# A two-layer decoder block in fp32: late columns of 192, high and low parts in one matmul, and a smaller matrix memory

## The chip, the cores and the metric

The kernel runs on all eight cores of one Trainium2 chip. Time is device time of the slowest core in microseconds (us). Every core computes the output of 64 of the 512 tokens (`OWN = 64`) and reads all the weights that it needs itself; the cores exchange nothing. A core's tokens are shifted to the right end of its 512 slots, so the tokens that it owns are always the last 64 slots, with the 128 slots of the attention window before them (`SEEN = 192`).

## The reference, cut to what matters

Two blocks follow each other. The change lies in the first layer of the second block, an mLSTM mixer, whose result goes through a residual and the rest of the network:

```
q, k, v, o, ig, fg = split(x @ w_in)             # 4 heads, DK = 128, DV = 256, x is 512 x 1024
log_i = soft_cap(ig + b_ig); log_f = log_sigmoid(soft_cap(fg + b_fg))
# per head, stabilised, causal in t:
s   = (q @ k.T) * exp(cumulated log_f + log_i - m_t)
h   = s @ v / max(|sum(s)|, exp(-m_t))
h   = (h - mean(h)) * rsqrt(var(h) + 1e-5) * head_g
mix = (sigmoid(o) * h) @ w_out
x   = layer_norm(alpha * x + mix)
```

Only the last layer's window reaches back, so q, o and h are needed for late tokens alone; k and v are needed for all 512.

## The kernel before, in words

**Products.** A product in fp32 is made of three TensorE matmuls on fp32r operands: W_hi by A_hi, W_lo by A_hi, W_hi by A_lo, where hi is the rounded value and lo the rest. Activations lie as `A[feature, chunk, token]`, eight chunks of 128 features. A phase (`qk2`, `o2`) goes through output tiles of 128 features; a tile takes 8 chunks x 3 matmuls into one PSUM bank of 512 columns, of which the banks 0 to 3 take turns. V blocks (`v2a`, `v2b`, four each, `value_product`, L851 to L853) have the tokens as outputs: a block is 24 matmuls of 512 columns into four banks, one a token tile.

**Weights.** SP fetches raw blocks (`W_raw`, two buffers); POOL splits each (a HOLD of one element, L711; `W_hi`, L712; `W_lo`, L714) into one of four slots, which come free when TensorE's tile four before is done. In fixed order, `early` and `grouped` only unroll loops.

**Late columns.** `columns` gives a phase's columns. The first four tiles of qk2 (q, a head each) and all eight of o2 compute `LATE`, the last 256 slots, with the three matmuls on 256 columns; tiles 4 to 7 of qk2 (k) have all 512. The first three tiles of qk2 are woven (`weave`, L777, L778, with `low_products`, L758): chunk by chunk, as the chunks of A come in. ACT copies a finished tile out of its bank (L2124 into MQK; L2138, a sigmoid, into O2), and the bank is free by that copy (`sums_read`).

**Decays.** DVE makes running sums and maxima of the gates in `ROWS`, splits them into three bf16 parts (`PARTS_B`, L2499 to L2504) and counts `m_rows`. TensorE turns the rows into columns at the end of qk2 (`memory_columns`, L1148; ACT puts them into MCOL, L1894, and their exponentials, L1895). `spread_maxima(h)` (L1162, L1164) spreads a head's row over 128 partitions by a matmul with a selection matrix; ACT makes the decays `DEC` of it. Heads 0 and 1 are spread before v2a, 2 and 3 behind its block 1.

**Matrix memory.** `matrix_memory` goes head by head: `scores` (L1176, k by q, fp32, two passes a matmul; the four key tiles see 256, 256, 256 and 128 late columns, 896 in all), DVE multiplies them by the decays (`weights`, L2511), `weigh` (L1187) multiplies by V with a column of ones beside it, for the late token tiles 2 and 3: eight outputs of 257 columns. `norm_scales` on DVE works out mean, variance and scale of a head's two outputs, ACT normalises them (L1924), TensorE turns them back (`turn_memory(f)`, L1208, two transposes of 128 x 128 for each of 8 half heads f), and DVE mixes them with O2 and the gain (`mix`, L2544). Scores of the next head stand ahead of a head's weighing on TensorE; f = 0 to 3 are turned ahead of the last head's weighing, 4 and 5 behind it, 6 and 7 behind `back block 0` of out2.

**out2.** Residuals (L1296, L1290), then `own_blocks` for the 64 own tokens (L1260: an output's four 512-column groups go in pairs to the two column halves of the array, 64 columns each) and `back_blocks` (L1245) for the 128 before.

Every engine goes through a fixed list of instructions, and waits on semaphores where it needs another's result. Nothing is planned at run time.

Of the kernel before, what the change touches and what calls it, by code (L numbers as in the profile page):

```python
# [62 lines left out]
LATE = slice(T // 2, T)  # L63
LATE_TILES = (2, 3)
MEMORY_FROM = {j: max(j * P, T // 2) for j in range(NT)}
MEMORY_AT = {0: 0, 1: 2 * P, 2: 4 * P, 3: 6 * P}
MEMORY = 7 * P
# [162 lines left out]
def build(nc, x, weights, gate_weights, wide_weights, constants, params, positions, ple_in, bias_rows, out):  # L230
    with ExitStack() as ctx:
# [11 lines left out]
        A_hi = sb("A_hi", [P, KD, T], F32R, first)  # L243
        A_lo = sb("A_lo", [P, KD, T], F32R, first)
# [13 lines left out]
        HOLD, HOLD_ACT = sb("HOLD", [1, 1 + W_SLOTS]), sb("HOLD_ACT", [1, 32])  # L258
# [43 lines left out]
        with ExitStack() as part:  # L302
            MQK = sb("MQK", [P, 8, T], F32, part)
            V2 = sb("V2", [P, NT, M_HEADS, M_DV + 1], F32, part)
            with ExitStack() as sub:
                X1_hi, X1_lo = sb("X1_hi", [P, T], F32R, sub), sb("X1_lo", [P, T], F32R, sub)
            O2 = sb("O2", [P, 8, T // 2], F32, part)
            MCOL = sb("MCOL", [P, NT, 2, M_HEADS], F32, part)
            DEC = sb("DEC", [P, M_HEADS, MEMORY], F32, part)
            STATS = SQ[:, 0, 0:M_HEADS * NT * 6].rearrange("p (h i c) -> p h i c", h=M_HEADS, i=NT)  # L310
            AGGR = SQ[:, 1, 0:M_HEADS * NT * 2].rearrange("p (h i c) -> p h i c", h=M_HEADS, i=NT)
# [136 lines left out]
        m_scaled = sem("m_scaled")  # L448
        late_gates = sem("late_gates")
# [79 lines left out]
        TURNED_BANK = [0, 1, 2, 6, 7, 3, 4, 5]
# [2444 lines left out]
```

## Time and profile before

| | us |
|---|---|
| median of three runs | 766.72 (765.6 to 767.17) |
| profiled execution | 767.61 |
| its span, on the slowest core (5) | 765.3 |
| spans of the eight cores | 759.1 to 765.3 |
| PE busy | 741.8 |
| DVE, ACT, POOL busy | 361.2, 302.5, 237.7 |

The profile is of one execution. Times in it count from the start of core 5's span. "PE" is TensorE's matmuls, "PEld" its weight loads. A matmul's duration in the timeline is from start to end; matmuls overlap, so the spacing of their starts is what one costs. The clock is a share of full speed. The stretches that the change touches: the weave of qk2 (288.9 to 298.8), the rest of qk2 (to 324.6), v2a and v2b (330.3 to 376.3), o2 (376.3 to 399.55), the matrix memory (to 419.15), out2 (from there).

### The profile page before, as it was taken

To read this page: it belongs to the slowest core of one execution; us is meant where nothing else is said; L and a number is where in the kernel's file an instruction comes from. 1 tells how busy PE (TensorE), PEld (TensorE's weight loads), DVE (VectorE), ACT (ScalarE), POOL (GpSimd) and SP (SyncE) were. 2 spreads that over 40 slices of the span, in tenths; PEclk is the share of its full clock that TensorE was granted. 3 is DMA by queue.
4 is the path that set the end of the run, shared out by engine and by line. 5 is a ranking of instruction groups with operands and counts; after the bars stand their busy time and mean duration, and the time that the engine had idled before them with its cause. 6 is when DMAs were issued, how large, how long until landed. Compare 5 with 4: busy or idle time off the path is not lost.

```text
span 765.3 us, 9624 instructions; the slowest of 8 cores (759.1 to 765.3 us)
## 1 busy us (share of the span) xinstructions
PE 741.8 (97%) x3800; PEld 514.4 (67%) x3800; DVE 361.2 (47%) x503; ACT 302.5 (40%) x565; POOL 237.7 (31%) x194
## 2 busy tenths in 40 slices
PE   6999999999999999979999999999999999989996
PEld 4888888766877887868898666666666464623332
DVE  3374877156468215910006687664556663320002
ACT  4113252266588005132212476664555672211101
POOL 3877557610334665966772000000000000000000
PEclk7999999999999999989999999999999999899999
DMA  8432232210011222332369666655666859599993
GB/s 233 180 131 84 84 108 85 102 39 2 29 56 62 83 90 76 110 111 83 104 221 332 197 232 231 202 213 215 220 221 220 259 191 316 175 343 322 344 347 135
DMA packets 24418, 129.84 MB, mean 170 GB/s; under 512 B 3971, under 2 KB 4659, under 8 KB 12979
## 3 DMA queue, kind: packets, MB, share of 16 engines
q1 hardware_dynamic: 23552, 127.00, 48.5%
q10 hardware_dynamic: 822, 2.23, 1.0%
q8 instruction: 30, 0.49, 0.3%
q14 instruction: 14, 0.11, 0.1%
HBM read 128.91 MB, written 0.26 MB: 169 GB/s over the span
## 4 chain that ended last, share of the span: by engine, by line
PE 89%; DVE 5%; ACT 4%; DMA 1%; issue 0%; SPq 0%; DVEq 0%
PE PS L1260 20%; PE PS L1245 15%; PE PS L811 5%; PE PS L813 5%; PE PS L812 5%; PE PS L851 3%; PE PS L853 3%; PE PS L852 3%; PE PS L939 2%; PE PS L1187 2%; DMA X<-in_x 1%; PE PS L937 1%; PE PS L938 1%; PE PS L989 1%; PE PS L974 1%; PE PS L1012 1%
## 5 line engine op out<-in xcount | busy, mean ns | idle before, releaser
L714 POOL TENSOR_TENSOR W_lo<-W_raw,W_hi 128x1024 fp32r<-128x1024 f32 x61 | 153.4, 2514 | 5.1
L811 PE MATMUL PS<-A_hi,W_hi 128*128 128x512 f32 (+1 forms) x256 | 92.5, 361 | 0.9 <-POOL W_lo L714 0.8
L812 PE MATMUL PS<-A_hi,W_lo 128*128 128x512 f32 (+1 forms) x256 | 92.0, 359 | 0.0
L813 PE MATMUL PS<-A_lo,W_hi 128*128 128x512 f32 (+1 forms) x256 | 92.0, 359 | 0.0
L711 POOL TENSOR_TENSOR HOLD<-HOLD 1x1 f32<-1x1 f32 x61 | 15.7, 257 | 160.1 <-PE PS L1060 63.5
L712 POOL TENSOR_SCALAR W_hi<-W_raw 128x1024 fp32r<-128x1024 f32 x61 | 63.7, 1045 | 0.0
L2564 DVE TENSOR_TENSOR WB_lo<-RING_OWN,WB_hi 128x1024 fp32r<-128x1024 f32 x42 | 50.8, 1223 | 17.3 <-ACT WB_hi L1933 15.1
L811 PEld LDWEIGHTS PS<-A_hi,W_hi 128*128 128x128 f32 x256 | 48.3, 189 | 9.9 <-issue 2.0
L813 PEld LDWEIGHTS PS<-A_lo,W_hi 128*128 128x128 f32 x256 | 48.3, 189 | 7.3
L812 PEld LDWEIGHTS PS<-A_hi,W_lo 128*128 128x128 f32 x256 | 48.4, 189 | 7.1
L1933 ACT ACTIVATE WB_hi<-RING_OWN 128x1024 fp32r<-128x1024 f32 x42 | 43.8, 1043 | 0.0
L2511 DVE SCALAR_TENSOR_TENSOR DEC<-PS,DEC 128x896 f32<-128x896 f32 x4 | 4.4, 1092 | 72.7 <-PE PS L1176 72.7
L851 PE MATMUL PS<-W_hi,A_hi 128*128 128x512 f32 x96 | 38.3, 399 | 0.0
L1260 PE MATMUL PS<-RING_OWN,XT 128*64 128x512 f32 x160 | 37.8, 611 | 0.5 <-issue 0.5
L852 PE MATMUL PS<-W_lo,A_hi 128*128 128x512 f32 x96 | 37.9, 395 | 0.0
L853 PE MATMUL PS<-W_hi,A_lo 128*128 128x512 f32 x96 | 37.8, 394 | 0.0
L2322 DVE RECIPROCAL PS<-MIX 128x512 f32<-128x512 f32 x8 | 26.9, 3356 | 17.4 <-ACT MIX L1721 17.4
L1670 ACT ACTIVATE HOLD_ACT<-HOLD_ACT 1x1 f32<-1x1 f32 x84 | 16.8, 200 | 45.6 <-PE PS L1245 45.5
L2564 DVE TENSOR_TENSOR WB_lo<-RING_LATE,WB_hi 128x1024 fp32r<-128x1024 f32 x24 | 28.8, 1222 | 12.1 <-ACT WB_hi L1933 10.8
L1245 PE MATMUL PS<-WB_hi,XB_hi 128*128 128x512 f32 x96 | 31.6, 410 | 0.6 <-DVE WB_lo L2564 0.6
L1245 PE MATMUL PS<-WB_lo,XB_hi 128*128 128x512 f32 x96 | 30.5, 400 | 0.0
L1245 PE MATMUL PS<-WB_hi,XB_lo 128*128 128x512 f32 x96 | 30.2, 397 | 0.0
(433 smaller groups left out, 1470.3 us busy)
## 6 DMA issues: line engine op xcount, KB each, us to landing
RING_OWN<-in_wide_weights SPq DMA_DIRECT2D x38, 1024.0 KB, 6.8
W_raw<-in_weights SPq DMA_DIRECT2D x61, 512.0 KB, 3.3
RING_LATE<-in_wide_weights SPq DMA_DIRECT2D x21, 1024.0 KB, 9.0
RING_LAST<-in_wide_weights SPq DMA_DIRECT2D x10, 1024.0 KB, 15.6
W_raw<-in_wide_weights SPq DMA_DIRECT2D x7, 1024.0 KB, 7.3
MIXED<-in_wide_weights SPq DMA_DIRECT2D x6, 1024.0 KB, 7.5
RING_MORE<-in_wide_weights SPq DMA_DIRECT2D x6, 1024.0 KB, 13.8
X<-in_x SPq DMA_DIRECT2D x4, 512.0 KB, 10.3
```

Of the source, the lines that this page charges most:

```text
L712: pool.tensor_scalar(W_hi[:, s, :], W_raw[:, r, :], 1.0, 1.0, ALU.mult, ALU.mult).then_inc(w_hi, 1)
L714: pool.tensor_tensor(W_lo[:, s, :], W_raw[:, r, :], W_hi[:, s, :].bitcast(F32), ALU.subtract).then_inc(w_lo, 1)
L811: pe.matmul(PS[:, bank, at], W_hi[:, slot, w], hi[:, kk, at], start=first, stop=False)
L812: pe.matmul(PS[:, bank, at], W_lo[:, slot, w], hi[:, kk, at], start=False, stop=False)
L813: done = pe.matmul(PS[:, bank, at], W_hi[:, slot, w], lo[:, kk, at], start=False, stop=last)
L851: pe.matmul(out, A_hi[:, k, tokens], W_hi[:, slot, w], start=k == 0, stop=False)
L852: pe.matmul(out, A_hi[:, k, tokens], W_lo[:, slot, w], start=False, stop=False)
L853: return pe.matmul(out, A_lo[:, k, tokens], W_hi[:, slot, w], start=False, stop=k == KD - 1)
L1245: done = pe.matmul(PS[:, bank, :], tokens, w[:, at], start=first and n == 0, stop=last and n == 2, skip_group_check=True)
L1260: done = pe.matmul(PS[h * OWN:(h + 1) * OWN, r.banks[2], :], own(k), w[:, h * T:(h + 1) * T], start=first, stop=last, skip_group_check=True)
L1933: act.activation(WB_hi[:, slot, :], raw, ACT.Copy).then_inc(wide_hi, 1)
L2564: dve.tensor_tensor(WB_lo[:, i % W_SLOTS, :], wide_raw(n), WB_hi[:, i % W_SLOTS, :].bitcast(F32), ALU.subtract).then_inc(wide_split, 1)
```

## The change

Late columns become the last 192 slots. `A_hi` and `A_lo` become one tensor `A[feature, chunk, part, token]`, so that one matmul can take the late columns of both parts side by side (384 columns); W_lo by A_hi (192) goes first. The halves of the sum then lie beside each other in a bank, and DVE adds them (`late_sum`) into MQK or O2. ACT waits for that: in qk2 it writes one element so that the count of copies goes on, in o2 it takes the sigmoid in place.

The scores' key tiles see 192, 192, 192 and 128 columns (704). Six outputs stand where eight were: four of tile 3, and for the 64 late columns of tile 2 two outputs that two heads share, each in one half of the columns. They are normalised in two groups of three. Twelve transposes stand where sixteen were; f = 4 to 7 are turned behind back block 0. A mix is two DVE instructions. `memory_columns` has seven small matmuls for eight, and three exponentials on ACT for one.

`spread_maxima` of heads 0 and 1 moves behind block 0 of v2a, and of heads 2 and 3 behind block 2.

The diff, cut to its core (lines with "..." stand for what is left out):

```diff
...
-LATE = slice(T // 2, T)
...
+LATE = slice(T - SEEN, T)
...
+MEMORY_UNITS = [(0, 3), (1, 3), (0, 2), (2, 3), (3, 3), (2, 2)]
...
-        A_hi = sb("A_hi", [P, KD, T], F32R, first)
-        A_lo = sb("A_lo", [P, KD, T], F32R, first)
+        A = sb("A", [P, KD, 2, T], F32R, first)
+        A_hi, A_lo = A[:, :, 0, :], A[:, :, 1, :]
...
+                        if late(i):
+                            done = pe.matmul(late_sums(i), w, both[:, :, LATE], start=False, stop=k == KD - 1,
+                                             skip_group_check=True)
...
+                def late_sums(bank):
+
+                    return PS[:, bank, 0:2 * SEEN].rearrange("p (a t) -> p a t", a=2)
...
+                            if late(i):
+                                pe.matmul(PS[:, i, 0:SEEN], W_lo[:, slot, w], moving[:, LATE], start=k == 0, stop=False,
+                                          skip_group_check=True)
...
-                def weigh(h):
-                    pe.wait_ge(m_w, h + 1)
-                    for i in LATE_TILES:
-                        n = 2 * h + i - LATE_TILES[0]
-                        if n >= 5:
-                            pe.wait_ge(m_normed, n - 4)
-                        for j in range(i + 1):
-                            mm = pe.matmul(memory_out_and_sum(h, i), decayed(h, j, i * P, P), V2[:, j, h, :],
-                                           start=j == 0, stop=j == i)
-                        mm.then_inc(m_weighed, 1)
+                def weigh(n):
+                    head, tile = MEMORY_UNITS[n]
+                    heads = (head,) if tile == NT - 1 else (head, head + 1)
+                    pe.wait_ge(m_w, heads[-1] + 1)
+                    if n >= 4:
+                        pe.wait_ge(m_normed, n - 3)
+                    for j in range(tile + 1):
+                        for h in heads:
+                            rows = slice(0, P) if len(heads) == 1 else slice(h % 2 * OWN, (h % 2 + 1) * OWN)
+                            first = MEMORY_FROM[tile]
+                            mm = pe.matmul(PS[rows, memory_bank(n), 0:M_DV + 1], decayed(h, j, first, (tile + 1) * P - first),
+                                           V2[:, j, h, :], start=j == 0, stop=j == tile, skip_group_check=True)
+                    mm.then_inc(m_weighed, 1)
...
+                scores(1)
+                weigh(0)
+                scores(2)
+                weigh(1)
+                weigh(2)
+                scores(3)
+                weigh(3)
+                pe.wait_ge(m_w, M_HEADS)
+                for f in range(4):
                     turn_memory(f)
+                weigh(4)
+                weigh(5)
...
-                pe.wait_ge(m_normed, 2 * (h + 1))
...
+                pe.wait_ge(m_normed, 3 * (h // 2 + 1))
+                if h % 2 == 0:
+                    pe.transpose(PS[:, TURNED_BANK[f], P:2 * P], H2F[:, h, 2, c * P:c * P + P], const("ident"))
+                pe.transpose(PS[:, TURNED_BANK[f], 0:P], H2F[:, h, 3, c * P:c * P + P], const("ident")).then_inc(m_turned, 1)
...
             def decays_beside(i):
                 if i == 6:
                     memory_columns()
-                if i == 7:
-                    spread_maxima(0)
-                    spread_maxima(1)
 
             def later_decays(b):
-                if b == 1:
-                    spread_maxima(2)
-                    spread_maxima(3)
+                if b in (0, 2):
+                    spread_maxima(b)
+                    spread_maxima(b + 1)
...
+                own_rows = PS[:, 6, NT * M_HEADS:(NT + 1) * M_HEADS].rearrange("p (c h) -> p c h", c=2)
+                act.activation(MAXIMA[:, :, 0:2], own_rows, ACT.Exp, scale=-2.0)
+                for half in range(2):
+                    rows = slice(half * OWN, (half + 1) * OWN)
+                    last = act.activation(MAXIMA[rows, :, 2], PS[rows, 6, (NT + 1) * M_HEADS + half:(NT + 2) * M_HEADS:2], ACT.Exp,
+                                          scale=-2.0)
+                last.then_inc(m_cols, 1)
...
-                    act.activation(MQK[:, 2 * i, LATE], bank[:, LATE], ACT.Copy).then_inc(by_act, 1)
+                    act.wait_ge(late_summed, i + 1)
+                    act.activation(HOLD_ACT[:, 40 + i:41 + i], HOLD_ACT[:, 0:1], ACT.Copy).then_inc(by_act, 1)
...
+                act.wait_ge(late_summed, M_HEADS + i + 1)
+                act.activation(O2[:, i, T // 2 - SEEN:], O2[:, i, T // 2 - SEEN:], ACT.Sigmoid).then_inc(by_act, 1)
...
+            def late_sum(phase, i, out):
+
+                dve.wait_ge(block_done, PLAN[phase].first + i + 1)
+                dve.tensor_reduce(out, PS[:, i % ACC, 0:2 * SEEN].rearrange("p (a t) -> p t a", a=2), mybir.AxisListType.X,
+                                  ALU.add).then_inc(late_summed, 1)
...
+                for i in range(WOVEN):
+                    late_sum("qk2", i, MQK[:, 2 * i, LATE])
...
+                late_sum("qk2", 3, MQK[:, 6, LATE])
...
                 weights(0)
-                for h in range(1, M_HEADS):
-                    weights(h)
-                    norm_scales(h - 1)
+                weights(1)
+                stats(0)
+                weights(2)
+                stats(1)
+                stats(2)
+                variances(0)
+                weights(3)
+                scales(0)
+                stats(3)
                 for f in range(4):
                     mix(f)
                 mixed_lo(0)
                 split_lo(1)
-                norm_scales(M_HEADS - 1)
+                stats(4)
+                stats(5)
+                variances(1)
+                scales(1)
...
+            for i in range(KD):
+                late_sum("o2", i, O2[:, i, T // 2 - SEEN:])
...
```

TensorE from the end of qk2 to the first V blocks. L1148 (L1166, L1167, L1169 after) are the gate columns, L1162 and L1164 (L1183, L1185) the spreads, L851 to L853 (L869 to L871) a V block. Before:

```order
L1148 MATMUL PS<-CONST,ROWS 128x4 [waits m_rows]
L1148 MATMUL PS<-CONST,ROWS 128x4 x7
L1162 MATMUL PS<-PARTS_B,SELECT_B 128x256 [waits m_rows]
L1162 MATMUL PS<-PARTS_B,SELECT_B 128x256
L1164 MATMUL PS<-PAST_B,IDENT_B 128x128 x2
L1162 MATMUL PS<-PARTS_B,SELECT_B 128x256 [waits m_cols]
L1162 MATMUL PS<-PARTS_B,SELECT_B 128x256
L1164 MATMUL PS<-PAST_B,IDENT_B 128x128 x2
L851 MATMUL PS<-W_hi,A_hi 128x512 [waits sums_read_act,w_lo]
```

After:

```order
L1166 MATMUL PS<-CONST,ROWS 128x4 [waits m_rows]
L1166 MATMUL PS<-CONST,ROWS 128x4 x3
L1167 MATMUL PS<-CONST,ROWS 128x4
L1169 MATMUL PS<-CONST,ROWS 64x4 x2
L869 MATMUL PS<-W_hi,A 128x512 [waits sums_read_act,w_lo]
...
L869 MATMUL PS<-W_hi,A 128x512 [waits sums_read_act]
...
L1183 MATMUL PS<-PARTS_B,SELECT_B 128x192 [waits m_rows]
L1183 MATMUL PS<-PARTS_B,SELECT_B 128x192
L1185 MATMUL PS<-PAST_B,IDENT_B 128x64
L1185 MATMUL PS<-PAST_B,IDENT_B 128x128
```

The 24 matmuls of V block 0, with their waits for ACT's copies, now stand ahead of the wait for the second count of `m_rows`.

TensorE in the matrix memory, from the weighing of head 2 (before) or output 2 (after) to the one behind the first transposes. L1176 (L1198) are scores, L1187 (L1212) the weighing, L1208 (L1235, L1236) transposes. Before:

```order
L1176 MATMUL PS<-MQK 128x256 [waits m_w]
L1176 MATMUL PS<-MQK 128x128
L1176 MATMUL PS<-MQK 128x256 x2
L1187 MATMUL PS<-V,DEC 128x257 [waits m_w]
L1187 MATMUL PS<-V,DEC 128x257 x2
L1187 MATMUL PS<-V,DEC 128x257 [waits m_normed]
L1187 MATMUL PS<-V,DEC 128x257 x3
L1208 MATMUL PS<-CONST,MQK 128x128 [waits m_normed,m_w]
L1208 MATMUL PS<-CONST,MQK 128x128
```

After:

```order
L1212 MATMUL PS<-V,DEC 64x257 [waits m_w]
L1212 MATMUL PS<-V,DEC 64x257 x5
L1198 MATMUL PS<-MQK 128x192 [waits m_w]
L1198 MATMUL PS<-MQK 128x192 x2
L1198 MATMUL PS<-MQK 128x128
L1212 MATMUL PS<-V,DEC 128x257 [waits m_w]
L1212 MATMUL PS<-V,DEC 128x257 x3
L1235 MATMUL PS<-CONST,MQK 128x128 [waits m_normed,m_w]
L1236 MATMUL PS<-CONST,MQK 128x128
```

Before, seven matmuls of a head stand between its scores and the transposes, and the transposes wait for the norm of the first head; after, one output of four matmuls stands there, and the transposes wait for the norm of outputs 0 to 2.

## Rows read from the trace of the kernel before

**Rows 1.** The page, busy time of each engine

```profile
PE 741.8 (97%) x3800; PEld 514.4 (67%) x3800; DVE 361.2 (47%) x503; ACT 302.5 (40%) x565; POOL 237.7 (31%) x194
```

**Rows 2.** Core 5 by stretch: us, busy PE PEld DVE ACT POOL, clock, DMA

```profile
287.00:299.00 12.00, 12.00 (x93) 9.57 (x93) 9.17 (x12) 6.31 (x12) 4.06 (x4) 1.00 0.21 78
...
324.50:330.30 5.80, 1.96 (x17) 1.51 (x17) 4.41 (x4) 2.57 (x5) 5.63 (x6) 0.70 0.39 126
...
643.00:652.00 9.00, 7.53 (x47) 6.18 (x43) 2.78 (x9) 0.95 (x3) 0.00 (x0) 0.81 0.82 289
```

**Rows 3.** PE's timeline, v2b into o2 (start, us, engine, line, operation)

```profile
376.08 0.39 PE L853 MATMUL PS<-W_hi,A_lo 128*128 128x512 f32 x1
376.30 0.28 PE L811 MATMUL PS<-A_hi,W_hi 128*128 128x256 f32 x1
376.42 0.28 PE L812 MATMUL PS<-A_hi,W_lo 128*128 128x256 f32 x1
```

**Rows 4.** PE's timeline in the first block's stick-breaking attention

```profile
212.70 0.33 PE L1091 MATMUL PS<-SP_lo,MINUS_R 128*128 128x384 f32 x1
212.87 0.34 PE L1094 MATMUL PS<-SP_lo,MINUS_R 128*128 128x384 f32 x1
```

**Rows 5.** Timelines of POOL and PE, qk2's tile 4

```profile
298.87 0.18 POOL L711 TENSOR_TENSOR HOLD<-HOLD 1x1 f32<-1x1 f32 x1 [7.59 <-PE PS L758]
...
302.67 0.47 PE L811 MATMUL PS<-A_hi,W_hi 128*128 128x512 f32 x1 [0.83 <-POOL W_lo L714]
```

**Rows 6.** Timeline of all engines, end of qk2 and V block 0

```profile
324.62 0.66 PE L1148 MATMUL PS<-CONST,ROWS 4*128 4x4 f32 x8
...
325.32 0.18 ACT L1894 ACTIVATE MCOL<-PS 128x16 f32<-128x16 f32 x1 [5.43 <-PE PS L1148]
...
326.12 2.39 POOL L714 TENSOR_TENSOR W_lo<-W_raw,W_hi 128x1024 fp32r<-128x1024 f32 x1
...
326.50 2.56 DVE L2504 TENSOR_TENSOR PARTS_B<-REST,PARTS_B 4x512 bf16<-4x512 f32 x1
...
327.02 0.60 ACT L2124 ACTIVATE MQK<-PS 128x512 f32<-128x512 f32 x1
...
329.12 0.61 PE L1162 MATMUL PS<-PARTS_B,SELECT_B 68*128 68x256 bf16 x2 [3.84 <-DVE PARTS_B L2504]
...
330.34 0.78 PE L851 MATMUL PS<-W_hi,A_hi 128*128 128x512 f32 x1
...
337.44 0.39 PE L851 MATMUL PS<-W_hi,A_hi 128*128 128x512 f32 x1
```

**Rows 7.** Timelines of POOL and PE, o2's last tile

```profile
392.78 0.18 POOL L711 TENSOR_TENSOR HOLD<-HOLD 1x1 f32<-1x1 f32 x1 [1.26 <-DMA W_raw<-in_weights]
...
396.61 0.36 PE L811 MATMUL PS<-A_hi,W_hi 128*128 128x256 f32 x1
```

**Rows 8.** Timelines of PE, DVE and ACT in the matrix memory and out2

```profile
399.55 3.28 PE L1176 MATMUL PS<-MQK 128*128 128x256 f32 x16
402.67 0.60 PE L1187 MATMUL PS<-V,DEC 128*128 128x257 f32 x2
...
402.87 1.09 DVE L2511 SCALAR_TENSOR_TENSOR DEC<-PS,DEC 128x896 f32<-128x896 f32 x1 [0.43 <-PE PS L1176]
...
408.14 1.02 ACT L1924 ACTIVATE MQK<-PS,SMALL 128x256 f32<-128x256 f32 x2 [0.43 <-DVE SMALL L2539]
...
415.68 3.20 PE L1187 MATMUL PS<-V,DEC 128*128 128x257 f32 x14
418.72 0.60 PE L1208 MATMUL PS<-CONST,MQK 128*128 128x128 f32 x4
...
422.45 3.60 PE L1260 MATMUL PS<-RING_OWN,MIXED 128*64 128x512 f32 x15
```

**Rows 9.** Core 1 in o2: its stretch (columns as in Rows 2)

```profile
394.00:400.00 6.00, 4.56 (x37) 4.33 (x36) 0.00 (x0) 0.65 (x2) 2.52 (x3) 1.00 0.99 306
```

**Rows 10.** Core 1 in o2: PE's timeline

```profile
396.60 0.36 PE L811 MATMUL PS<-A_hi,W_hi 128*128 128x256 f32 x1 [1.44 <-POOL W_lo L714]
```

More of the change, by code:

```diff
@@ L737, in product @@
             def product(phase, hi, lo, ready, ready_at, beside=None, woven=False,
-                        between=None, apart=False, order=range(KD), columns=lambda i: slice(0, T)):
+                        between=None, apart=False, order=range(KD), late=lambda i: False):
                 ph = PLAN[phase]
@@ L809, in tile @@
                             first, last = count + b == 0, count + b * KD == per * KD - 1
[L810 to L813 removed]
+                            if late(i):
+                                pe.matmul(PS[:, bank, 0:SEEN], W_lo[:, slot, w], hi[:, kk, LATE], start=first, stop=False,
+                                          skip_group_check=True)
+                                done = pe.matmul(late_sums(bank), W_hi[:, slot, w], A[:, kk, :, LATE], start=False, stop=last,
+                                                 skip_group_check=True)
+                            else:
+                                pe.matmul(PS[:, bank, :], W_hi[:, slot, w], hi[:, kk, :], start=first, stop=False)
+                                pe.matmul(PS[:, bank, :], W_lo[:, slot, w], hi[:, kk, :], start=False, stop=False)
+                                done = pe.matmul(PS[:, bank, :], W_hi[:, slot, w], lo[:, kk, :], start=False, stop=last)
                         done.then_inc(block_done, 1)
@@ L1162, in spread_maxima @@
                     pe.matmul(PS[:, bank, LATE], SELECT_B[:, h * P:h * P + P], PARTS_B[:, LATE], start=True, stop=True)
-                for t in LATE_TILES:
-                    mm = pe.matmul(PS[:, plain + 1, t * P:t * P + P], IDENT_B[:], PAST_B[:], start=False,
+                for first, last in ((T - SEEN, T - P), (T - P, T)):
+                    mm = pe.matmul(PS[:, plain + 1, first:last], IDENT_B[:], PAST_B[:, first % P:], start=False,
                                    stop=True, skip_group_check=True)
@@ L1191, in matrix_memory @@
[L1191 to L1200 removed]
+                        pe.wait_ge(m_w, h - 1)
+                    else:
+                        pe.wait_ge(by_act, PLAN["o2"].before + KD - 2 + 2 * h)
@@ L1628, in _ @@
             back_blocks("out2", range(0, 1), mixed_back, opened=True)
-            for f in range(KD - 2, KD):
+            for f in range(4, KD):
                 turn_memory(f)
@@ L2510, in weights @@
                     dve.wait_ge(m_dec, h + 1)
[L2511 to L2523 removed]
+                    done = 0
@@ new lines, in weights, with stats @@
+                    for at, width in MEMORY_PARTS:
+                        part = DEC[:, h, done:done + width]
+                        last = dve.scalar_tensor_tensor(out=part, in0=memory_scores(h, at, width), scalar=float(M_DK ** -0.5),
+                                                        in1=part, op0=ALU.mult, op1=ALU.mult)
+                        done += width
+                    last.then_inc(m_w, 1)
+                def stats(n):
+                    den = SMALL[:, 32 + 4 * (n // 3) + n % 3:33 + 4 * (n // 3) + n % 3]
+                    dve.wait_ge(m_weighed, n + 1)
+                    own(dve.tensor_copy(den, memory_sum(n)))
+                    own(dve.bn_stats(STATS[:, n, :], memory_out(n)))
```

191 lines of the change are left out of this document (84 added, 107 removed).

## The prediction

> **What bounds the kernel now.** I read the page first, then busy time and granted clock of the stretches that the diff touches, then the timelines in them with who released whom. By the page [rows 1] TensorE sets the time: PE is busy 741.8 of 765.3 us (97%); DVE, ACT and POOL are far below. Such an average hides who sets the pace in one stretch, so I take the four stretches apart. In the weave of qk2 (287 to 299) PE is busy 12.00 of 12.00 us at clock 1.00 [rows 2]: there fewer columns are less time. Around the end of qk2 (324.5 to 330.3) it is busy 1.96 of 5.80 and the mean clock is 0.70: a stall. In o2 PE has no long gap, but its last tile starts at 396.61, just when POOL's last weights are there: POOL began them at 392.78 after a wait for a DMA [rows 7]. In the memory stage (from 399.55) PE goes from scores to weighing to transposes without a gap [rows 8]. So the change is worth its matmul count in the weave and the memory stage, a removed stall in v2a, and in o2 only what POOL lets through.
>
> The profiled execution took 767.61 us, of which 765.3 are the span; the median of the runs is 766.72. I sum against the profiled execution, and take the 0.9 us between it and the median off at the end.
>
> **Weave (qk2 tiles 0 to 2).** Before, 3 tiles x 8 chunks x 3 = 72 matmuls of 256 columns, one every 0.12 us [rows 3]: 8.64 us. After, 24 of 192 columns (W_lo by A_hi) and 24 of 384 (W_hi by high and low side by side). 384 columns take 0.17 (212.70 to 212.87) [rows 4]. 192 columns don't occur in the trace. Nearest below are 128 columns, four in 0.43 (418.72 to 419.15) [rows 8], 0.11 each, hardly less than 0.12 at 256, so it is not the columns that set this spacing. At columns alone 192 would be 0.09; at half rate they would cost what 384 do, 0.17. I take 0.113, between its neighbours. 24 x (0.113 + 0.17) = 6.79: **-1.85 us** (ends -2.4 and -0.5).
>
> **Tile 3 of qk2.** It shrinks by 8 x (0.36 - 0.283) = 0.6 us and gains nothing: tile 4 waits for POOL, which can start that tile's weights only when the weave frees a buffer (released by PE at 298.87; PE goes on at 302.67 after 0.83 idle) [rows 5]. These 3.8 us move with the weave's end, so PE's wait grows to 1.4. Sum 0.
>
> **End of qk2, and V block 0.** I count from 324.6, where tile 7 ends and PE turns the gate columns. Before, it then stands 3.84 us for DVE's PARTS_B until 329.12, spreads two heads until 330.34, and only then starts V block 0; block 1 starts at 337.44 [rows 6], 12.8 after tile 7. The 24 matmuls of block 0 took 7.1 us where 24 x 0.225 (512 columns [rows 3]) is 5.4: this fall of the clock cost 1.7. After, block 0 goes ahead of the spreads. It has a wait of its own: its third token tile needs the bank that ACT empties with its copy of tile 7, and that copy is queued behind MCOL, the table load and now three exponentials for one. Before, MCOL starts 0.7 after tile 7, the copy 1.7 after MCOL and takes 0.60 [rows 6]; with two more exponentials of 0.2 that is 3.4. PE is there at 0.6 + 6 x 0.225 = 2.0: 1.4 idle. The other 18 matmuls end at 7.5; the spreads, with 576 columns a head for 768, cost between 0.45 and 0.9 (1.22 before, at the lower clock), I take 0.65; block 1 starts at 8.15: **-4.65 us**. The later two spreads shrink by 0.1. What now hides PARTS_B (326.50 for 2.56 us, done 4.5 after tile 7) is block 0: PE asks for it at 7.5. DVE's sum of tile 3 ahead of it takes between 0.5 (384 elements, by 1.09 for 896 [rows 8]) and 2.5 (a DVE operation of 512 elements beside POOL [rows 6]), and tile 7 ends 1.85 earlier while DVE's chain does not all move with it, so 0 to 2 us of cover are left. If it is gone, each us late is a us lost. On PE only v2a is queued behind that wait, on POOL the weights that v2a's blocks free.
>
> **o2.** By count 8 tiles x 8 chunks x (0.36 - 0.283) save 4.9 us. But the last tile's weights are there 20.3 us after o2's start (376.30 to 396.61) [rows 3, 7], made by POOL one block after the other from the moment v2b frees buffers, and by their DMA. So the last tile starts at 20.3 as before, PE's gap ahead of it grows to about 2.7 (0.6 a tile kept from four or five tiles), and only the last tile itself is shorter (8 x 0.283 = 2.26): o2 takes 20.3 + 2.26 = 22.6 where it took 23.25 (376.30 to 399.55): **-0.65 us**. Ends: 0, and -1.9 if POOL's wait of 1.26 for its DMA [rows 7] goes because buffers come free earlier. DVE adds up 8 sums here, which ACT's sigmoids now wait for. Head 1's scores wait for the last sigmoid: 0.5 (sum) + 0.5 (an ACT pass of 256 columns [rows 8]) after o2's end, under head 0's scores of 1.2, so nothing as long as these lie in front; without them 1.0.
>
> **Memory stage and out2.** Scores of two heads take 399.55 to 402.67 [rows 8], 1.56 a head for 896 columns; at 704 columns 1.23. Four heads: -1.3. Weighing takes 14 passes in 3.04 (415.68 to 418.72), so 0.434 a matmul of two passes, 28 matmuls in 12.2 us. After: four outputs of 4 (6.95), and two paired outputs of 6 matmuls of 64 columns each. Whether two halves run at once is told by L1260, whose passes go to the two halves in turn: 15 of 512 columns in 3.6 us, 0.24 each, where 512 columns at the weighing's rate (0.217 for 257) would be 0.43. So I take pairs as concurrent, 2 x 3 x 0.434 = 2.6 (bound, one after the other: 5.2): -2.6. Four transposes fewer at 0.11: -0.4.
>
> Against it stands a new wait. The outputs are normalised in two groups of three, not in four of two. PE reaches the first transpose after 4.9 (scores) + 3 x 1.74 + 1.3 = 11.4 us. The first group's third output is done at 8.5, and head 3's scores at 9.7; on DVE the weights of that head (1.09 for 896 columns, after 0.43) stand ahead of the group's scales, so these come at 11.2, and three normalisations on ACT at 0.51 each [rows 8] end at 12.8. PE idles 1.4 us; before, that norm was hidden under a whole head's weighing. Behind that wait on PE stand the transposes, outputs 4 and 5, and all of out2. The mixes become two instructions each; half lie under out2's first back block, the others cost 0.2. Four changes between full and half columns at 0.05: 0.2. Sum: -1.3 - 2.6 - 0.4 + 1.4 + 0.4 = **-2.5 us** (ends -4.3 if the norm still hides, and +0.1 if the halves don't overlap).
>
> Here a page speaks against the change. The Trainium skill, TensorEngine Tiling (Array Packing), Key Properties, says that changing the tiling mode drains TensorE. If each of the four changes cost the difference between a matmul's length (0.28) and its spacing (0.12) [rows 3], that would be 0.6 for my 0.2 and the sum 0.4 higher. No row here shows such a drain by itself.
>
> **Clock.** Falls follow PE's gaps: 643 to 652 has clock 0.81, and 324.5 to 330.3 has 0.70 with its gap of 3.84 [rows 2, 6]; on core 1 a gap of 1.44 in o2 left the clock at 1.00 [rows 9, 10]. After the change there are four gaps of that order: 1.4 before tile 4, 1.4 in block 0, 2.7 in o2, 1.4 before the transposes. Only 2.7 lies clearly above what passed. One fall at the price above: +1.7.
>
> **Sum:** -1.85 - 4.75 - 0.65 - 2.5 + 1.7 = -8.05. From the profiled execution's 767.61 that is 759.5; from the median **758.6 us**. Stages behind keep their order, and the end moves with PE.
>
> **Rivals.**
> - *No new fall:* 756.9. For it core 1's gap of 1.44, against it that of 2.7.
> - *A fall in all four gaps:* 3 x 1.7 more, 763.7. For it the 0.81 at 643.
> - *The new matmuls aren't what they say:* 192 columns at half rate cost 1.35 in the weave and 0.45 in o2's last tile, 760.4; halves one after the other cost 2.6, 761.2; both 763.0.
> - *DVE's sums hold POOL up in o2:* four sums of 0.5 ahead of the last weights, 760.6. Against it: beside DVE's operation of 2.56 us at 326.50 POOL's pass took 2.39 [rows 6], so there it is DVE that gives way. The Trainium skill, SBUF — State Buffer, Who interferes with whom, has tensor_reduce never contending with GpSimd on trn2; by it this rival is empty.
> - *Slower:* the clock falls in o2's gap of 2.7 and stays at the lower of its two levels (1.2 for 2.4 GHz) through the memory stage, which has a gap of its own 11 us later. Its 14.5 us of matmuls then take twice that: 758.6 + 14.5 - 1.7 = 771.4. It loses time once more than 9.8 us of work run at that level. Against it: before, 3.84 idle cost 1.7 us and no more.
>
> **How the numbers follow.** Forecast 758.6: 0.45. No fall 756.9: 0.18. All falls 763.7: 0.13. Other matmuls 760.4 to 763.0: 0.12. POOL held up 760.6: 0.05. Slower 771.4: 0.07. The range runs from 755.3 (no fall, and POOL's 1.26 or the hidden norm gained) to 764.0 (all falls): it leaves out the slower case and the far ends of the others, about 0.2. A measurement tells some 0.2% (1.5 us) from no change: faster by more than that 0.88, within it 0.05, slower 0.07.
>
> **What would show it.** Right: in the weave a pair of matmuls every 0.28 us; V block 0 right behind tile 7 with one wait for ACT inside, block 1 some 8 us after tile 7; o2 still 22.6 us long, with PE waiting for POOL ahead of the last tile; a paired output in 1.3 us; 1.4 idle ahead of the first transposes. Wrong: o2 shorter by over 2 us, paired outputs of 2.6, POOL's passes longer beside the sums, a clock below 0.9 through the memory stage, PE waiting for PARTS_B behind block 0.

## The result, and the profile after

The changed kernel takes 758.15 us (median of four runs, 756.87 to 760.72), the kernel before 766.94 in the same comparison (765.6 to 767.96): the ratio is 0.9891, with a 95% interval from 0.9859 to 0.9922. That is 8.8 us less; 758.6 was predicted. The spans of the cores were 759.1 to 765.3 us and are 749.3 to 755.7. On the chips of the experiments below some cores ran at a clock of 0.81 from somewhere between 660 and 690 us on, in many executions of every kernel, so totals are given there only of executions in which every core's mean clock was 0.975 or more, and no total where there was none.

The page's busy times, slowest core (2), answer to [rows 1]: PE is 11.2 us less busy, at the same share of the span.

```profile
span 755.7 us, 9442 instructions; the slowest of 8 cores (749.3 to 755.7 us)
...
PE 730.6 (97%) x3701; PEld 501.6 (66%) x3701; DVE 363.5 (48%) x511; ACT 299.7 (40%) x563; POOL 236.9 (31%) x194
```

I cut the trace of every core into the stages of the prediction, from start to start of the first matmul of each:

| stage, us | predicted change | before, eight cores | after, eight cores |
|---|---|---|---|
| weave to tile 4 | -1.85 | 13.8 | 11.9 |
| tile 4 to the end of tile 7 | 0 | 22.0 | 22.0 |
| tile 7 to V block 1 | -4.65 | 12.3 to 13.5 | 8.0 |
| V block 1 to o2 | -0.1 | 38.9 | 38.8 |
| o2 | -0.65 | 23.0 to 24.7 | 20.9 to 23.5 |
| matrix memory up to the residuals | -2.5 | 19.6 | 17.1 (17.5 to 18.0 on cores 1, 2, 4) |

From the start of the weave to the residuals that is 129.5 to 132.4 us before and 118.7 to 121.9 after.

PE on core 5 at the end of tile 3 and at tile 4 (start, length, operation; in brackets the idle time before it and who ended it), which answers to [rows 3 to 5]:

```profile
296.05 0.25 PE L824 MATMUL PS<-A,W_lo 128*128 128x192 f32 x1
296.14 0.36 PE L826 MATMUL PS<-A,W_hi 128*128 128x384 f32 x1
296.34 0.25 PE L824 MATMUL PS<-A,W_lo 128*128 128x192 f32 x1
...
298.08 0.47 PE L829 MATMUL PS<-A,W_hi 128*128 128x512 f32 x1 [1.30 <-POOL W_lo L715]
```

From start to start the 192 columns take 0.09 and the 384 take 0.20: a pair costs 0.29, where 0.283 was predicted as 0.113 and 0.17. The weave itself got 1.75 us shorter (9.90 before, 8.15 after). Tile 3's gain is all but given back in the wait for POOL, 1.30 where it was 0.83.

All engines on core 5 at the end of qk2 [rows 6]:

```profile
320.06 0.41 PE L1166 MATMUL PS<-CONST,ROWS 4*128 4x4 f32 x4
...
320.78 0.18 ACT L1915 ACTIVATE MCOL<-PS 128x16 f32<-128x16 f32 x1 [5.46 <-PE PS L1169]
...
321.93 2.59 DVE L2545 TENSOR_TENSOR PARTS_B<-REST,PARTS_B 4x512 bf16<-4x512 f32 x1
...
322.33 0.34 ACT L1920 ACTIVATE SMALL<-PS 64x2 f32<-64x2 f32 x2
322.70 0.60 ACT L2151 ACTIVATE MQK<-PS 128x512 f32<-128x512 f32 x1
...
327.58 0.34 PE L1183 MATMUL PS<-PARTS_B,SELECT_B 68*128 68x192 bf16 x2
...
328.07 0.47 PE L869 MATMUL PS<-W_hi,A 128*128 128x512 f32 x1
```

```profile
323.35 0.50 PE L869 MATMUL PS<-W_hi,A 128*128 128x512 f32 x1 [1.03 <-ACT MQK L2151]
```

The stall of 3.84 us has become one of 1.03, inside V block 0, for the copy that ACT has queued behind the columns. PARTS_B is there at 324.5 and PE asks for it at 327.58: it is hidden with 3 us to spare, and the spreads have no wait of their own. Block 1 starts 8.0 us after tile 7 (8.15 predicted). The stretch (us, busy PE, PEld, DVE, ACT, POOL, clock, DMA) keeps its clock, where it was 0.70 [rows 2]:

```profile
320.00:328.10 8.10, 7.07 (x43) 5.45 (x42) 4.37 (x4) 2.51 (x7) 7.93 (x7) 1.00 0.39 133
```

The memory stage on core 5, PE alone [rows 8]:

```profile
387.83 2.73 PE L1198 MATMUL PS<-MQK 128*128 128x192 f32 x16
390.40 1.90 PE L1212 MATMUL PS<-V,DEC 128*128 128x257 f32 x8
392.14 1.36 PE L1198 MATMUL PS<-MQK 128*128 128x192 f32 x8
393.33 3.35 PE L1212 MATMUL PS<-V,DEC 128*128 128x257 f32 x20
396.61 1.46 PE L1198 MATMUL PS<-MQK 128*128 128x192 f32 x8
397.91 1.90 PE L1212 MATMUL PS<-V,DEC 128*128 128x257 f32 x8
401.00 0.30 PE L1235 MATMUL PS<-CONST,MQK 128*128 128x128 f32 x1 [1.19 <-ACT MQK L1950]
```

The 20 passes from 393.33 to 396.61 are one output of eight (1.74, as from 390.40 to 392.14) and a paired one of twelve: 1.54 us, where 1.3 was predicted. The wait ahead of the transposes is 1.19, where 1.4 was predicted.

In o2 the cores part ways. A block is here a tile's raw weights; block 60, the last, belongs to o2's last tile. POOL and PE on core 2, the slowest [rows 7]:

```profile
378.72 0.18 POOL L712 TENSOR_TENSOR HOLD<-HOLD 1x1 f32<-1x1 f32 x1
...
383.68 0.18 POOL L712 TENSOR_TENSOR HOLD<-HOLD 1x1 f32<-1x1 f32 x1 [1.32 <-DMA W_raw<-in_weights]
...
384.96 2.34 POOL L715 TENSOR_TENSOR W_lo<-W_raw,W_hi 128x1024 fp32r<-128x1024 f32 x1
```

```profile
387.44 0.33 PE L824 MATMUL PS<-A,W_lo 128*128 128x192 f32 x1 [2.42 <-POOL W_lo L715]
```

and on core 5:

```profile
379.33 2.37 POOL L715 TENSOR_TENSOR W_lo<-W_raw,W_hi 128x1024 fp32r<-128x1024 f32 x1
381.65 0.18 POOL L712 TENSOR_TENSOR HOLD<-HOLD 1x1 f32<-1x1 f32 x1
...
382.93 2.37 POOL L715 TENSOR_TENSOR W_lo<-W_raw,W_hi 128x1024 fp32r<-128x1024 f32 x1
```

```profile
385.44 0.33 PE L824 MATMUL PS<-A,W_lo 128*128 128x192 f32 x1 [1.04 <-POOL W_lo L715]
```

On core 5 PE waits twice for POOL, 1.08 us ahead of tile 6, which starts at 381.84, and 1.04 ahead of tile 7; the forecast had one gap of 2.7. On cores 0, 3, 5 and 6 POOL does not wait for the DMA of the last block, and o2 takes 20.9 to 21.0 us. On cores 1, 2, 4 and 7 it waits 1.00 to 1.32: on the first three o2 takes 23.1 to 23.5, PE's last gap of 2.1 to 2.4 being followed by a fall of the clock; on core 7 it takes 22.1, with a gap of 2.28 and no fall. The clock after that gap, by stretch (us, busy PE, PEld, DVE, ACT, POOL, clock, DMA), core 2 and then core 5:

```profile
387.00:392.00 5.00, 4.55 (x20) 4.59 (x21) 0.56 (x1) 0.13 (x1) 0.97 (x3) 0.66 1.01 306
```

```profile
387.00:392.00 5.00, 5.00 (x31) 4.71 (x30) 2.47 (x5) 1.85 (x3) 3.77 (x5) 1.00 0.98 280
```

Core 2's last tile takes 3.54 us (387.44 to 390.98) where core 5's takes 2.39 (385.44 to 387.83), and its memory stage 0.4 more: the fall costs it 1.5 us. The fall of the prediction is there, on the three cores with the longest spans (754.8 to 755.7).

### The profile page after: what moved, and what is told of

The parts are those of the page before. It is cut to its first block, busy times and chain, and to the rows that moved or that the text cites. A ratio compares the mean times of both kernels' runs of the same rounds, so it can differ in the third digit from the quotient of the medians.

```text
span 755.7 us, 9442 instructions; the slowest of 8 cores (749.3 to 755.7 us)
## 1 busy us (share of the span) xinstructions
PE 730.6 (97%) x3701; PEld 501.6 (66%) x3701; DVE 363.5 (48%) x511; ACT 299.7 (40%) x563; POOL 236.9 (31%) x194
## 4 chain that ended last, share of the span: by engine, by line
PE 89%; ACT 3%; POOL 2%; DVE 2%; DMA 2%; issue 1%; SPq 0%; DVEq 0%; POOLq 0%
PE PS L1286 20%; PE PS L1271 15%; PE PS L829 5%; PE PS L830 5%; PE PS L831 5%; PE PS L869 3%; PE PS L871 3%; PE PS L870 3%; PE PS L957 2%; PE PS L955 1%; PE PS L956 1%; PE PS L1007 1%; PE PS L992 1%; POOL W_lo L715 1%; DMA X<-in_x 1%; PE PS L1030 1%
## 5 line engine op out<-in xcount | busy, mean ns | idle before, releaser
L829 PE MATMUL PS<-A,W_hi 128*128 128x512 f32 x184 | 72.0, 391 | 1.4 <-POOL W_lo L715 1.3
L831 PE MATMUL PS<-A,W_hi 128*128 128x512 f32 x184 | 71.6, 389 | 0.0
L830 PE MATMUL PS<-A,W_lo 128*128 128x512 f32 x184 | 71.6, 389 | 0.0
L829 PEld LDWEIGHTS PS<-A,W_hi 128*128 128x128 f32 x184 | 34.5, 188 | 10.3 <-issue 2.3
L831 PEld LDWEIGHTS PS<-A,W_hi 128*128 128x128 f32 x184 | 34.5, 188 | 7.2
L830 PEld LDWEIGHTS PS<-A,W_lo 128*128 128x128 f32 x184 | 34.6, 188 | 7.0
L869 PE MATMUL PS<-W_hi,A 128*128 128x512 f32 x96 | 37.8, 394 | 1.0 <-ACT MQK L2151 1.0
L871 PE MATMUL PS<-W_hi,A 128*128 128x512 f32 x96 | 37.4, 389 | 0.0
L870 PE MATMUL PS<-W_lo,A 128*128 128x512 f32 x96 | 37.4, 389 | 0.0
L2510 DVE TENSOR_REDUCE O<-PS 128x192 f32<-128x384 f32 x8 | 4.5, 558 | 63.6 <-PE PS L826 63.6
```

The lines of the kernel that those rows point to most:

```text
L829: pe.matmul(PS[:, bank, :], W_hi[:, slot, w], hi[:, kk, :], start=first, stop=False)
L830: pe.matmul(PS[:, bank, :], W_lo[:, slot, w], hi[:, kk, :], start=False, stop=False)
L831: done = pe.matmul(PS[:, bank, :], W_hi[:, slot, w], lo[:, kk, :], start=False, stop=last)
L869: pe.matmul(out, A_hi[:, k, tokens], W_hi[:, slot, w], start=k == 0, stop=False)
L870: pe.matmul(out, A_hi[:, k, tokens], W_lo[:, slot, w], start=False, stop=False)
L871: return pe.matmul(out, A_lo[:, k, tokens], W_hi[:, slot, w], start=False, stop=k == KD - 1)
```

## The experiments

**The spreads back.** The part that moves the maxima, undone:

```diff
+                if i == 7:
+                    spread_maxima(0)
+                    spread_maxima(1)
             def later_decays(b):
-                if b in (0, 2):
-                    spread_maxima(b)
-                    spread_maxima(b + 1)
+                if b == 1:
+                    spread_maxima(2)
+                    spread_maxima(3)
```

> The changed kernel with one part undone: the maxima of heads 0 and 1 are spread ahead of V block 0 again, those of heads 2 and 3 behind block 1. Theory (the stall at the end of qk2 is the largest term): block 1 starts 12.5 to 13 us after tile 7 ends instead of 8.0, PE waits 3 to 4 us for PARTS_B, the clock falls once there, and the whole kernel takes 4.7 us more than the changed one, about 763. Rival (the stall is taken up again later, since POOL and the fetches pace v2a and o2): o2 starts no later than 1 us after the changed kernel's, and the time stays within 1.5 us of 758.2.

Block 1 started 12.0 to 13.1 us after tile 7 on six cores, with the stall of 3.8 and a clock of 0.73 to 0.86 over the stretch; the weave, the V blocks and, but for one fall, the memory stage stood as in the changed kernel. So the theory holds for the stage, 4.0 to 5.1 us on these cores. Its total was 762.96, of one execution. On cores 0 and 6 the stall was only 1.8, and block 1 came at 8.5 and 10.1. DVE and POOL on core 0 and then on core 1 show why:

```profile
315.71 1.56 DVE L2543 TENSOR_TENSOR REST<-ROWS,PARTS_B 4x512 f32<-4x512 f32 x1
316.82 2.70 POOL L715 TENSOR_TENSOR W_lo<-W_raw,W_hi 128x1024 fp32r<-128x1024 f32 x1
317.31 2.50 DVE L2545 CAST PARTS_B<-REST 4x512 bf16<-4x512 f32 x1
...
319.82 1.03 POOL L713 TENSOR_SCALAR W_hi<-W_raw 128x1024 fp32r<-128x1024 f32 x1
...
319.99 1.41 DVE L2548 TENSOR_TENSOR PARTS_B<-REST,PARTS_B 4x512 bf16<-4x512 f32 x1
```

```profile
317.80 2.45 POOL L715 TENSOR_TENSOR W_lo<-W_raw,W_hi 128x1024 fp32r<-128x1024 f32 x1
318.03 2.77 DVE L2543 TENSOR_TENSOR REST<-ROWS,PARTS_B 4x512 f32<-4x512 f32 x1
320.83 1.30 DVE L2545 CAST PARTS_B<-REST 4x512 bf16<-4x512 f32 x1
...
321.93 2.39 POOL L715 TENSOR_TENSOR W_lo<-W_raw,W_hi 128x1024 fp32r<-128x1024 f32 x1
...
322.31 2.56 DVE L2548 TENSOR_TENSOR PARTS_B<-REST,PARTS_B 4x512 bf16<-4x512 f32 x1
```

The same operations take 1.3 to 1.6 us or 2.5 to 2.8: the long ones lie beside a W_lo pass of POOL, the short ones beside a W_hi pass.

**Three matmuls in o2.**

```diff
-                            if late(i):
-                                pe.matmul(PS[:, bank, 0:SEEN], W_lo[:, slot, w], hi[:, kk, LATE], start=first, stop=False,
...
+                            if late(i) and phase == "o2":
+                                pe.matmul(PS[:, bank, 0:SEEN], W_hi[:, slot, w], hi[:, kk, LATE], start=first, stop=False)
+                                pe.matmul(PS[:, bank, 0:SEEN], W_lo[:, slot, w], hi[:, kk, LATE], start=False, stop=False)
+                                done = pe.matmul(PS[:, bank, 0:SEEN], W_hi[:, slot, w], lo[:, kk, LATE], start=False, stop=last)
```

DVE copies the bank where it added up halves.

> The changed kernel with o2's late tiles back to three matmuls a chunk, now of 192 columns (no halves to add up; DVE only copies the bank). Theory (POOL's chain sets o2's end): PE's work in o2 grows by about 8 x 8 x 0.05 = 3 us, the gaps ahead of the last tiles shrink by that, and o2 gets longer only by the last tile's 0.4 us: 21.3 on the cores whose block 60 comes without a wait for its DMA, 23.5 on the others; time within 1 us of the changed kernel. Rival (TensorE sets it): o2 longer by 3 us, 761.

o2 took 21.4 to 22.9 us, mean 22.2; the changed kernel's mean is 22.0. A tile costs PE 2.68 us for 2.28, and yet the stage is hardly longer on the whole. On cores 1, 2 and 4, where POOL did not wait for block 60, it took 21.4 to 21.6 for 20.9 to 21.0, PE being busy without a gap. On the cores where it did (0, 3, 5, 6) o2 took 22.4 to 22.9, PE's last gap was smaller (1.28 at most) and no clock fell. So the joined matmul, worth 3 us by the count, gives 0.5 to 0.6 where POOL doesn't wait, and where it does its shorter tiles turn into a longer gap.

**Three matmuls in qk2.** The same three lines for `phase == "qk2"`, in the weave too.

> The changed kernel with qk2's late tiles (the woven three and tile 3) back to three matmuls a chunk of 192 columns, without the halves to add. Theory (in the weave PE's matmul count is what lasts): the weave takes 24 x 0.05 = 1.2 us more than the 8.0 of the changed kernel if a matmul of 192 columns is limited by its weight load at 0.113, and 0 more if it costs the 0.09 that the changed kernel's row shows between two of its starts. Tile 4 starts later by the same. Rival (DVE's sums cost something on the way): the time falls below the changed kernel's.

The weave to tile 4 took 13.14 us on all cores (11.88 joined, 13.77 before). The rows of core 2 at tile 3 show a matmul of 192 columns every 0.11 us:

```profile
296.80 0.27 PE L824 MATMUL PS<-A,W_lo 128*128 128x192 f32 x1
296.91 0.27 PE L825 MATMUL PS<-A,W_hi 128*128 128x192 f32 x1
297.02 0.27 PE L823 MATMUL PS<-A,W_hi 128*128 128x192 f32 x1
```

So of the 1.9 us 0.6 come from 192 columns for 256, and 1.3 from having two matmuls for three. Its totals were 759.5 and 759.7.

**Blocks 58 and 60 split by ACT and DVE.**

```diff
+                if n in OTHERS:                       # POOL leaves 58 and 60 out
+                    return
...
+                    act.activation(W_hi[:, n % W_SLOTS, :], W_raw[:, n % RAW_SLOTS, :], ACT.Copy).then_inc(hold_set, 1)
...
+                    dve.tensor_tensor(W_lo[:, n % W_SLOTS, :], W_raw[:, n % RAW_SLOTS, :], W_hi[:, n % W_SLOTS, :].bitcast(F32),
+                                      ALU.subtract).then_inc(w_lo, 1)
```

> The changed kernel, but blocks 58 and 60 (o2's tiles 5 and 7) are split by ACT (W_hi) and DVE (W_lo) instead of POOL. Theory (POOL's one-after-the-other chain and its wait for the last DMA set o2): the last weights are there 15 to 16 us after o2's start instead of 18 to 21, PE runs through, o2 takes 18.4 to 19 us on all cores, no clock falls at 388 on cores 1, 2 and 4, time 753 to 755. Rival 1 (the DMA of the last blocks sets it): o2 stays at 21 to 23.5. Rival 2 (DVE beside POOL is slowed): DVE's W_lo of block 58 takes 2.4 us or more and POOL's passes grow, o2 20 to 21 us.

o2 took 19.3 to 20.1 us on all eight cores, less than the changed kernel's best and not quite the 18.4 to 19 of the theory, and no clock fell there: POOL's chain was the bound. DVE's W_lo took 1.23 and POOL's 2.36 to 2.40, so the second rival is out. What is left is a gap of 0.8 to 1.3 ahead of tile 6, whose raw block comes 3.3 us after its buffer is free (POOL on core 2).

```profile
376.80 0.18 POOL L715 TENSOR_TENSOR HOLD<-HOLD 1x1 f32<-1x1 f32 x1 [3.33 <-DMA W_raw<-in_weights]
```

**The wide weights later.**

```diff
+            sp.wait_ge(w_in[(N_BLOCKS - 1) % RAW_SLOTS], 16 * ((N_BLOCKS - 1) // RAW_SLOTS + 1))
             for pair, (slot, use, free_at, handed_over) in enumerate(RING_PLACES):
```

> The changed kernel, but SP holds the first wide weights (RING_OWN, 1 MB each) back until the last small block (60) has landed. Theory (the wide transfers issued right behind block 60 share the 16 DMA engines with it, and so it comes 4.5 instead of 3.3 us after its issue on some cores): POOL's wait for W_raw of block 60 falls to at most 0.3 us on every core, o2 takes 20.9 on all of them, and none of the falls at 388 to 390 is left. Rival (it is the transfers of other cores, or chance): three of eight cores still show waits of 1 us and more and o2 of 22 to 24.

o2 took 20.9 to 21.5 us on all eight cores, POOL did not wait for block 60 on any, and none of the falls was left. The DMA view of 379 to 385 us on core 2 (size, us from issue to landing), in the changed kernel and then in this one, gives block 60's transfer, and in the changed kernel the wide ones too:

```profile
RING_OWN<-in_wide_weights SPq DMA_DIRECT2D x5, 1024.0 KB, 14.7
W_raw<-in_weights SPq DMA_DIRECT2D x1, 512.0 KB, 4.8
```

```profile
W_raw<-in_weights SPq DMA_DIRECT2D x1, 512.0 KB, 3.4
```

So on this core block 60 lands 1.4 us earlier when no wide transfer is issued right behind it. That alone doesn't part the cores, though: in the changed kernel all eight issue the first wide transfer 0.37 us behind block 60, and on cores 0, 3, 5 and 6 it lands within 3.1 to 3.3 us all the same, on cores 1, 2, 4 and 7 within 4.6 to 4.9. The late ones are one of each pair of neighbours (0 and 1, 2 and 3, and so on), and in the ten profiles in which the wide transfers follow at once exactly one core took over 4.4 us in 36 of 40 pairs. So the rival of other cores' transfers is still open: the experiment held the wide transfers back on all cores together, and does not tell a core's own from its neighbour's.

**Halves one after the other.**

```diff
-                    for j in range(tile + 1):
-                        for h in heads:
+                    for h in heads:
+                        for j in range(tile + 1):
```

> The changed kernel with the matmuls of a paired output in another order: all of one head's (one half of the columns), then all of the other's. Theory (the two halves run at once because they take turns): a paired output takes 2.6 us instead of 1.3, the memory stage 2.6 us more, 19.7 instead of 17.1. Rival (64 columns cost half as much by themselves, in any order): no change.

Neither came out: the memory stage took 18.1 us (18.2 and 18.6 on cores 0 and 4, behind a fall), 1.0 more. PE on core 5:

```profile
391.84 3.83 PE L1212 MATMUL PS<-V,DEC 128*128 128x257 f32 x20
395.60 1.46 PE L1198 MATMUL PS<-MQK 128*128 128x192 f32 x8
```

Less the 1.74 of the full output, a pair takes 2.02 us, where it takes 1.54 in turns. The start times of the single passes tell why. A full pass comes 0.217 after the one before. In turns the passes of the two halves start 0.007 apart, and the next two 0.217 later, so that four passes of a half take as long as two full ones (changed kernel, core 5, narrow windows before and in the pair):

```profile
394.63 0.60 PE L1212 MATMUL PS<-V,DEC 128*128 128x257 f32 x2
...
395.43 0.60 PE L1212 MATMUL PS<-V,DEC 128*64 128x257 f32 x4
```

The halves thus run at once from the first pass to the last, 1.30 for the twelve as predicted, and the 0.24 on top lies at the changes between full and half columns. One after the other, a pass still comes 0.217 after the one before it in its half, but the second half begins 0.49 after the first and not 1.30: the halves overlap in part, which neither the theory nor the rival had. A pass of half the columns is no cheaper by itself.

**Two orders.** ACT copies tile 7 ahead of the columns, DVE makes the scales ahead of head 3's weights:

```diff
-                if i == 6:
+                if i == 7:
                     memory_columns()
...
-                weights(3)
                 scales(0)
+                weights(3)
```

> The changed kernel with two orders turned round: on ACT the copy of qk2's tile 7 goes ahead of the gate columns and their exponentials, and on DVE the scales of the first three outputs go ahead of head 3's weights. Theory (both new waits come from what is queued ahead on ACT and DVE): PE's wait of 1.03 us in V block 0 goes, block 1 starts 7.0 instead of 8.0 us after tile 7 and the spreads still don't wait; PE's wait of 1.19 us ahead of the first transposes falls to 0.3 or less, and the memory stage takes 16.2 instead of 17.1 us. Rival: the spreads now wait for PARTS_B or for the columns (some 1 us given back), or the transposes wait for head 3's weights instead (m_w), the memory stage staying at 17.

Block 1 started 6.7 us after tile 7 with no wait inside block 0, and the memory stage took 16.3, the wait ahead of the transposes being 0.37. Both waits were queueing, worth 1.3 and 0.8 us. Its total was 758.8 all the same, no less than the changed kernel's: in this execution o2 took 23.7 to 23.8 with a fall on cores 1, 3 and 5, which had the longest spans. On core 1, the longest (757.0), the weave to the residuals took 119.3, 2.3 less than on the changed kernel's slowest core, and the rest 349.1 for 347.2. So what was gained was in part lost behind these stages; whether the change of order has a share in that isn't shown.

**Together.** The two orders with blocks 57, 58 and 60 split by ACT and DVE; then with 58 and 60 and the wide weights held back; then with all of these.

> The changed kernel with the two orders turned round and with blocks 57, 58 and 60 of o2 split by ACT and DVE instead of POOL. Theory (POOL's chain is all that holds o2, and both waits are queueing): o2 takes 18.4 to 18.8 us without a gap over 0.5, V block 1 starts 7.0 after tile 7, the memory stage takes 16.2; against the changed kernel's 8.0, 20.9 to 23.5 and 17.1 to 18.0 that is 4.4 to 7.7 us, so some 752 us where the changed kernel takes 758. Rival (the stages behind are paced by their DMA): the stages get shorter, and out2 and the first MLP give it back.

> The changed kernel with the two orders turned round, blocks 58 and 60 split by ACT and DVE, and the first wide weights held back until block 60 has landed. Theory (POOL's chain and the wide transfers beside block 60 are all that hold o2): o2 takes 19.3 us on every core with one gap of some 0.9, no clock falls near 388, block 1 is 6.7 after tile 7, the memory stage 16.3; 1.3 + 1.6 to 4.6 + 0.8 to 1.7 us less than the changed kernel, 4 to 7 us, about 752 where that takes 758. Rival (the wide weights now come too late for out2 and the first MLP): the rest of the kernel grows by 1 us or more, and the gain shrinks to 2 to 4.

> As the one before, but blocks 57, 58 and 60 are split by ACT and DVE. Theory (each raw buffer's cycle of 3.3 us fetch and split sets the pace, and ACT with DVE splits in 2.3 where POOL takes 3.6): the last weights come 15.2 us after o2's start, o2 runs without a gap in 18.4 us on every core, 0.9 less than the other. Rival (the three engines take turns on the same two raw buffers, so the order of the blocks holds them up): o2 stays at 19 to 20.5 with gaps of 0.6 to 1.0 ahead of tiles 6 and 7.

Block 1 came 6.7 us after tile 7 and the memory stage took 16.3 (17.2 on one core, behind a fall) in all three. o2 took 20.1 to 23.2, 19.3 to 20.0, and 20.2 to 23.0, where the theories had 18.4 to 18.8, 19.3 and 18.4: three blocks for ACT and DVE are worse than two, and worse even than the rival of the third version had it. POOL on core 4 of the first version shows a block that has to wait for DVE's:

```profile
380.00 2.41 POOL L720 TENSOR_TENSOR W_lo<-W_raw,W_hi 128x1024 fp32r<-128x1024 f32 x1 [1.22 <-DVE W_lo L2872]
```

The second version is the best: from the weave to the residuals it takes 115.0 to 115.6 us on every core, the changed kernel beside it (run once more) 118.7 to 122.8. Its block 60 still took 4.86 us on core 6, with that core's wide transfers held back.

> The version with the two orders, blocks 58 and 60 split by ACT and DVE and the wide weights held back, once more, beside the kernel before on another chip, since the long stretch behind the memory stage ran at a lower clock on some cores of the chips so far and hid what the stages give. Theory: where the clock holds, the time is 4 to 7 us below the changed kernel's 758.2 on such a chip, 751 to 754, and 13 to 15 below the kernel before beside it. Rival (the stages' gain is given back behind out2): 756 to 758.

It ran once more, on the same chip: its stages were the same on six cores; on cores 4 and 5 o2 took 21.7 and 20.1, the raw block of tile 6 coming 4.1 us after its buffer was free, and on core 4 a fall followed a gap of 1.69. The totals of the second and the third version stay open. The first version's totals were 754.8, 756.4 and 756.5, against 757.3 and 759.6 of the changed kernel on another chip.

## Why the prediction was right, and where it was off

- **What bounds which stage**: right for the weave and the end of qk2, where experiments gave back 1.3 of 1.9 and 4.0 to 5.1 us, and for the memory stage, where the start times of the passes show it. In o2 it was right that POOL's chain sets the end after the change.
- **Weave**: 1.75 for 1.85 (1.9 up to tile 4), though the pair's prices were 0.09 and 0.20 for 0.113 and 0.17. That a matmul of 192 columns by itself is held at 0.11 is right.
- **Tile 3 gives nothing; PE's wait 1.4**: 1.30.
- **End of qk2, -4.65**: 4.3 to 5.5. The new wait was 1.03 by the profile, 1.19 from start to start, for 1.4: ACT's copy was done 3.24 after tile 7 for 3.4.
- **o2, -0.65**: the term that was mis-sized. I took core 5's start of the last tile, 20.3 us, for all cores. It holds a wait of 1.26 for a DMA, and that wait is no part of the chain: without it the last tile starts at 18.5 after the change, and o2 takes 20.9. Before, cores 0, 3, 4 and 7 had no such wait, PE had no gap there and o2 took 23.0, so that the change is worth 2.1 without the wait. Where the wait came after the change, with a fall, o2 took 23.1 to 23.5. The end of -1.9 was for the right wait with the wrong reason: on core 5 the raw buffer came free 0.4 earlier in o2, but the transfer itself took 3.2 for 4.8, and it was never late when the wide transfers were held back in the changed kernel.
- **Memory stage, -2.5**: 2.5, but made up otherwise. From start to start on core 5 the scores gave 1.1 (for 1.3), the weighing 2.1 (for 2.6, less 0.2 for the changes of columns), six transposes that leave the stage 0.6 (for 0.4), and the wait cost 1.35 (for 1.4); the 0.2 for the mixes doesn't show in the stage. These misses cancel, which is luck.
- **One fall at 1.7**: three of eight cores fell in o2, for 1.5 on core 2; the gaps of 1.03 to 1.30 let the clock be. On core 5, from whose rows the sum was worked out, there was no fall, as its wait came in two parts of 1.08 and 1.04. From the weave to the residuals this core takes 118.8 for 130.25, 11.5 us less, where the sum without a fall had 9.75.
- **The total**: the forecast's 758.6 is nearer than its steps. o2 gives more than was taken off for it, and the fall that takes this back is only on cores whose block 60 came late; these set the time. In the profiled execution, 10.1 us shorter where the sum had 8.05, 2.1 us come from where the slowest core's weave begins (286.8 for 288.9), which the change doesn't touch. That the median came out within 0.5 us is in part luck.
- **Rivals**: halves not overlapping, half rate and the low clock through the whole stage did not come. In o2 POOL's W_lo took 2.34 to 2.41 beside DVE's sums of 0.56, so these don't hold it up; that agrees with the rule on tensor_reduce in the Trainium skill, SBUF — State Buffer, Who interferes with whom.
- **Changes between full and half columns, 0.05 each**: mis-sized. On core 5 the first pass of a pair starts 0.31 after the last full pass, for 0.217, and the second of its half 0.27 after the first. The first full pass behind a pair starts 0.32 after the last one of its first half, and the next 0.27 later, for 0.16 among scores. That is some 0.15 going in and 0.2 coming out, 0.7 us for four changes where the sum had 0.2. The trace agrees with the rule that changing the tiling mode drains TensorE (the Trainium skill, TensorEngine Tiling (Array Packing), Key Properties), and the 0.6 worked out beside it in the prediction was the nearer figure.

## What to carry to other kernels

Where one engine prepares for another, the bound of a stage is a chain through both and their transfers, and it differs from core to core: read it on all cores before taking one core's row for the stage. A saving on the engine that waits turns into a longer wait, and such a wait can cost the clock as well: of four last gaps of 2.1 to 2.4 us in o2, three were followed by a fall. Ahead of a new wait, look at what is queued before its releaser: turning two orders round took 2.1 us off the two new waits.

## What was not expected of the hardware

Twelve passes in two column halves take 1.54 us in turns, 2.02 one half after the other, and would take 2.60 in full columns; of the 1.54 only 1.30 are passes, and the rest lies where PE goes from full to half columns and back. A DVE operation of 4 x 512 elements takes 1.3 to 1.6 us beside a W_hi pass of POOL and 2.5 to 2.8 beside a W_lo pass, which itself took 2.4 to 2.7 there. Of two neighbouring cores mostly one alone gets its last small block late. A gap of 2.28 on core 7 left the clock at 1.00, while 2.1 to 2.4 on cores 1, 2 and 4 did not.
